# Feed-forward and gated blocks read x without the norm's root, and GpSimd scales the gate

## The diff under test

In phases 1, 4, 6 and 8 TensorE transposes x itself. The root of a row is put back later: for the gate, TensorE turns the 256 roots into a row that is the same on all partitions (`turn_scales`), ScalarE copies it to `rb` (`scales_out`), and GpSimd multiplies every summed gate tile by it; VectorE's convolution or ScalarE's silu waits for that. The up half isn't scaled: in the gated block the root enters with the factor 0.5 at the output (`half_r`), in the feed-forward it falls out in the norm of the output, whose squares are scaled by it. The squares and roots of x are made later than before, the sum of the up bank now stands before the convolution, and the transposes of the next phase stand earlier. Declarations of the new buffers and semaphores are left out below, as is the factor 1/1024 in the table of events that goes with the new squares, and the same move of `turn_x(4, 0)` at the end of the second attention.

```diff
@@ -56,6 +56,7 @@
 LEVELS = [64, 32, 16, 8, 4, 2, 1, 0]
 
 PHASES = ["na", "ffn", "ple", "da", "ffn", "ple", "glu", "mix", "glu", "ple"]
+UNSCALED = [1, 4, 6, 8]
 GAIN = [0, 8, 16, 24, 32, 40, 48, 56, 64, 72]
 G_QA, G_SUBLN, N_VEC = 80, 83, 84
 N_EARLY = 56
@@ -121,7 +122,7 @@
                 n_slab(mat, i % 2, (i // 2) * 512, 512, key)
 
     def norm_stage(ph, t):
-        if PHASES[ph] != "ple":
+        if PHASES[ph] != "ple" and ph not in UNSCALED:
             count["x"] += 2
             X[f"n{ph}.{t}"] = count["x"]
         stage(f"n{ph}.{t}", 2 if PHASES[ph] == "ple" else 0, (0, 1) * 4)
...
@@ -543,13 +547,15 @@
                     i, c = E[names[raised[0]]]
                     n, scale, squares, parts = EV[i]
                     if parts > 1:
-                        for p in range(parts - 1):
+                        for p in range(parts):
                             pool.wait_ge(sq_done, squares - parts + p + 1)
-                            link(pool.tensor_scalar(ms[:, c + p:c + p + 1], ssq[:, c + p:c + p + 1],
-                                                    ms[:, c + p - 1:c + p] if p else EPS, None, ALU.add))
-                        pool.wait_ge(sq_done, squares)
-                        link(pool.tensor_scalar(ms[:, c + parts - 1:c + parts], ssq[:, c + parts - 1:c + parts],
-                                                ms[:, c + parts - 2:c + parts - 1], None, ALU.add))
+                            so_far = ms[:, c + p - 1:c + p] if p else EPS
+                            if scale is None:
+                                link(pool.tensor_scalar(ms[:, c + p:c + p + 1], ssq[:, c + p:c + p + 1],
+                                                        so_far, None, ALU.add))
+                            else:
+                                link(pool.tensor_scalar(ms[:, c + p:c + p + 1], ssq[:, c + p:c + p + 1],
+                                                        scale, so_far, ALU.mult, ALU.add))
                         pool.tensor_tensor(rstd[:, c:c + 1], ms[:, c + parts - 1:c + parts], mhalf[:, 0:1], ALU.pow)                            .then_inc(rstd_done, 1)
                     else:
                         pool.wait_ge(sq_done, squares)
@@ -615,6 +621,12 @@
                 if ph == 6:
                     pool.dma_start(lbr, bass.AP(w["hg_lb_logits_2"].tensor, 0, [[0, P], [HGW, 2], [1, HGW]]))\
                         .then_inc(lb_loaded, 16)
+                if ph in UNSCALED:
+                    for c in range(FT):
+                        evacuated(pool, up_bank(ph, c))
+                        if c == 0:
+                            pool.wait_ge(scales_ready, UNSCALED.index(ph) + 1)
+                        pool.tensor_tensor(gsum[:, c % 2, :], gsum[:, c % 2, :], rb, ALU.mult).then_inc(gate_scaled, 1)
                 if ph == 7:
                     powers("ckv1")
 
@@ -713,7 +725,12 @@
                         act.wait_ge(acc_full, ACC[ph] + 2 * t + q + 1)
                     else:
                         act.wait_ge(down_done, B[f"down{ph}"] + FT - 1 + 2 * t + q)
-                    square_sum(junk[:, 2 * t + q, :], acc[:, 2 * t + q, :], E[f"post{ph}.{t}"][1] + q, 1.0 / 32)
+                    scale = 1.0 / 32
+                    if ph in UNSCALED:
+                        i, c = E[f"pre{ph}.{t}"]
+                        act.wait_ge(rstd_done, i + 1)
+                        scale = rstd[:, c:c + 1]
+                    square_sum(junk[:, 2 * t + q, :], acc[:, 2 * t + q, :], E[f"post{ph}.{t}"][1] + q, scale)
 
             def gates(ph, n):
                 i, c = E[f"pre{ph}.{n // 2 if n < 4 else 1}"]
@@ -727,14 +744,22 @@
                 feed(b + 5)
                 post(ph, 0)
                 feed(b + 6)
+                post(ph, 1, (0,))
+                tile_parts(ph + 1, 0, range(4))
+                post(ph, 1, (1,))
+                tile_parts(ph + 1, 0, range(4, 8))
                 pre(ph + 1, 0)
-                post(ph, 1)
-                tile_parts(ph + 1, 0, range(4))
                 pre(ph + 1, 1)
-                tile_parts(ph + 1, 0, range(4, 8))
                 tile_parts(ph + 1, 1)
 
+            def scales_out(ph):
+                act.wait_ge(scales_full, UNSCALED.index(ph) + 1)
+                act.activation(rb, acc[:, 0, 0:S], ACT.Copy).then_inc(scales_ready, 1)
+
             def gated_end(ph):
+                if ph + 1 in UNSCALED:
+                    gated_end_unscaled(ph)
+                    return
                 b = B[ph] + 1
                 gates(ph, 1)
                 pre(ph + 1, 0)
@@ -751,14 +776,26 @@
                 feed(b + 7 if ph < 9 else 0)
                 tile_parts(ph + 1, 1)
 
+            def gated_end_unscaled(ph):
+                b = B[ph] + 1
+                gates(ph, 1)
+                feed(b + 6)
+                gates(ph, 2)
+                tile_parts(ph + 1, 0, range(4))
+                gates(ph, 3)
+                pre(ph + 1, 0)
+                tile_parts(ph + 1, 0, range(4, 8))
+                gates(ph, 4)
+                pre(ph + 1, 1)
+                tile_parts(ph + 1, 1)
+                feed(b + 7)
+
             def mixer_end():
                 b = B["wo7"]
                 feed(b + 6)
+                tile_parts(8, 0)
                 pre(8, 0)
-                pre(8, 1, (0,))
-                tile_parts(8, 0, range(5))
-                pre(8, 1, (1,))
-                tile_parts(8, 0, range(5, 8))
+                pre(8, 1)
                 tile_parts(8, 1)
                 feed(b + 7)
 
@@ -955,15 +992,19 @@
                     if c == EARLY_UP and ple_next(ph):
                         full(act, G[f"pT{ph + 1}"])
                         split(aux_hi[:, 2:4, :], bank(G[f"pT{ph + 1}"], 2))
+                    if c == 0:
+                        scales_out(ph)
                     if c % 2 == 0:
-                        feed(b + 3 * j + 3)
+                        feed(b + 3 * j + (3 if c else 4))
                     if kind == "ffn":
                         act.wait_ge(conv_done, c0 + c + 1)
+                    else:
+                        act.wait_ge(gate_scaled, c0 + c + 1)
+                    if kind == "ffn":
                         act.activation(glu[:, c % 2, :], cbuf[:, c % 2, :], ACT.Gelu_apprx_tanh).then_inc(act_done, 1)
                     else:
-                        evacuated(act, g)
                         act.activation(glu[:, c % 2, :], gsum[:, c % 2, :], ACT.Silu).then_inc(act_done, 1)
-                    if c % 2 == 0:
+                    if c % 2 == 0 and c:
                         feed(b + 3 * j + 4)
                     if c >= 2:
                         act.wait_ge(down_done, d0 + c - 1)
@@ -1212,7 +1253,13 @@
                 for q in qs:
                     dve.wait_ge(sq_done, EV[i][2] - 1 + q)
                     half = slice(q * 512, (q + 1) * 512)
-                    ins = dve.tensor_tensor(xn[:, t, half], acc[:, 2 * t + q, :], gb[:, half], ALU.mult)
+                    if ph in UNSCALED:
+                        r = E[f"pre{ph}.{t}"][1]
+                        ins = dve.scalar_tensor_tensor(out=xn[:, t, half], in0=acc[:, 2 * t + q, :],
+                                                       scalar=rstd[:, r:r + 1], in1=gb[:, half],
+                                                       op0=ALU.mult, op1=ALU.mult)
+                    else:
+                        ins = dve.tensor_tensor(xn[:, t, half], acc[:, 2 * t + q, :], gb[:, half], ALU.mult)
                 if 1 in qs:
                     link(ins)
 
@@ -1244,12 +1291,12 @@
                 b = B[f"wo{ph}"]
                 feed(b + 5)
                 post(ph, 0)
-                normed(ph + 1, 0)
-                post_scaled(ph, 1)
-                tile_parts(ph + 1, 0, range(2))
+                post_scaled(ph, 1, (0,))
+                tile_parts(ph + 1, 0, range(4))
+                post_scaled(ph, 1, (1,))
+                tile_parts(ph + 1, 0, range(4, 6))
                 post_added(ph, 1)
-                tile_parts(ph + 1, 0, range(2, 8))
-                normed(ph + 1, 1)
+                tile_parts(ph + 1, 0, range(6, 8))
                 tile_parts(ph + 1, 1)
                 feed(b + 6)
 
@@ -1269,7 +1316,22 @@
                     dve.wait_ge(x_ready, 4 * 9 + 3 + (c0 > 512))
                 dve.tensor_tensor(xn[:, 1, c0:c1], x[:, 1, c0:c1], gb[:, c0:c1], ALU.mult).then_inc(out_scaled, 1)
 
+            def gated_end_unscaled(ph):
+                b = B[ph] + 1
+                add_gated(ph, 0)
+                add_gated(ph, 1)
+                feed(b + 6)
+                add_gated(ph, 2)
+                tile_parts(ph + 1, 0, range(4))
+                add_gated(ph, 3)
+                tile_parts(ph + 1, 0, range(4, 8))
+                add_gated(ph, 4)
+                tile_parts(ph + 1, 1)
+
             def gated_end(ph):
+                if ph + 1 in UNSCALED:
+                    gated_end_unscaled(ph)
+                    return
```

(85 more changed lines are left out.)

## The computation

```python
def rms_norm(x, g):
    return x * rsqrt(mean(x * x, axis=-1) + EPS) * g      # one root for each row of x

# feed-forward (phases 1 and 4): F = 2816, conv over rows with three taps and a bias, on the gate half
def conv_glu_ffn(h, w_in, conv_w, conv_b, w_out):
    gate, up = split(h @ w_in)
    return (gelu(conv3(gate, conv_w) + conv_b) * up) @ w_out
x = x + rms_norm(m, g[1])                                  # end of attention
f = conv_glu_ffn(rms_norm(x, g[2]), ...)
x = x + rms_norm(f, g[3])

# gated block (phases 6 and 8)
def swiglu(x, w_gate, w_up, w_down):
    return (silu(x @ w_gate) * (x @ w_up)) @ w_down
h = h + 0.5 * swiglu(rms_norm_2(h, ln_ffn1), w1_gate, w1_up, w1_down)
```

## The kernel as it stood

| | us |
|---|---|
| median of 3 runs | 1246.79 (1246.77 to 1249.62) |
| profiled execution, its own time | 1247.61 |
| span of the profile | 1245.9 |
| PE busy | 1214.6 (97%) |
| DVE busy | 913.1 (73%) |
| ACT busy | 670.9 (54%) |
| POOL busy | 126.3 (10%) |
| chain that ended last | PE 84%, DVE 7%, ACT 5%, issue 2% |

### Profiler output for the unedited kernel

How to read it: one execution, slowest core, us unless ns; L and a number is a source line. 1 busy time by engine, 2 the same in 40 slices (tenths; PEclk the granted TensorE clock), 3 DMA queues, 4 the chain that set the end, 5 groups by cost and what they waited for, 6 DMA issues and landing times.

```text
span 1245.9 us, 17734 instructions
## 1 busy us (share of the span) xinstructions
PE 1214.6 (97%) x6970; PEld 1053.0 (85%) x6970; DVE 913.1 (73%) x1192; ACT 670.9 (54%) x1058; POOL 126.3 (10%) x256
## 2 busy tenths in 40 slices
PE   7999999999999998999999999999999999999997
PEld 7899888888879887888888888888797888888886
DVE  6757687888866587977888778666775767666665
ACT  6656554444676776434346755444586445444445
POOL 4000310000120011000001200000107420000002
PEclk9999999999999999999999999999999999999999
DMA  8834276665445344556654465665454126555550
GB/s 246 244 135 154 101 228 203 203 203 183 156 152 170 136 153 144 180 192 204 203 203 143 155 206 199 203 203 194 137 176 169 53 87 225 182 180 177 174 201 34
DMA packets 149015, 214.51 MB, mean 172 GB/s; under 512 B 4411, under 2 KB 114429, under 8 KB 148933
## 3 DMA queue, kind: packets, MB, share of 16 engines
q1 hardware_dynamic: 145612, 205.39, 49.0%
q0 software_dynamic: 1632, 4.71, 1.5%
q10 hardware_dynamic: 1688, 3.28, 0.7%
HBM read 212.30 MB, written 1.06 MB: 171 GB/s over the span
## 4 chain that ended last, share of the span: by engine, by line
PE 84%; DVE 7%; ACT 5%; issue 2%; POOL 1%; DMA 1%; POOLq 0%; ACTq 0%; DVEq 0%
PE work L2153 23%; PE work L2156 12%; PE acc L1776 8%; PE acc L1777 8%; PE acc L1778 8%; PE work L1776 5%; PE work L1778 5%; PE work L1777 5%; PE work L1798 2%; PE work L1965 2%; ACT w_hi L677 2%; DVE hT_both L1187 1%; ACT xn L681 1%; PE acc L1941 1%; DVE w_lo L1178 1%
## 5 line engine op out<-in xcount | busy, mean ns | idle before, releaser
L1178 DVE TENSOR_TENSOR w_lo<-raw,w_hi 128x2048 fp32r<-128x2048 f32 x195 | 441.8, 2275 | 29.7 <-ACT w_hi L677 29.7
L677 ACT ACTIVATE w_hi<-raw 128x2048 fp32r<-128x2048 f32 x195 | 368.6, 1895 | 6.6 <-DMA raw<-in_na_w_qkv 6.6
L2153 PE MATMUL work<-hT_both,w_hi 128*128 128x512 f32 x1280 | 318.6, 391 | 0.0
L2153 PEld LDWEIGHTS work<-hT_both,w_hi 128*128 128x128 f32 x1280 | 235.0, 188 | 45.3
L2156 PEld LDWEIGHTS work<-hT_both,w_lo 128*128 128x128 f32 x1280 | 174.6, 190 | 12.5
L2156 PE MATMUL work<-hT_both,w_lo 128*128 128x256 f32 x1280 | 178.5, 282 | 0.0
L1776 PE MATMUL acc<-w_hi,aux_hi 128*128 128x512 f32 x400 | 158.2, 396 | 2.8 <-DVE aux_lo L1530 2.8
L1777 PE MATMUL acc<-w_lo,aux_hi 128*128 128x512 f32 x400 | 156.6, 392 | 0.0
L1778 PE MATMUL acc<-w_hi,aux_lo 128*128 128x512 f32 x400 | 155.8, 389 | 0.0
L1504 DVE TENSOR_REDUCE Z<-work 128x256 f32<-128x512 f32 x88 | 60.5, 687 | 77.6 <-PE work L2156 74.6
L548 POOL TENSOR_SCALAR ms<-ssq 128x1 f32<-128x1 f32 x30 | 17.0, 565 | 896.9 <-ACT Z L681 459.0
(11 more groups left out here) (242 smaller groups left out, 1865.1 us busy)
## 6 DMA issues: line engine op xcount, KB each, us to landing
raw<-in_ffn_w_in SPq DMA_DIRECT2D x44, 1024.0 KB, 5.7
raw<-in_ffn_w_out SPq DMA_DIRECT2D x22, 1024.0 KB, 5.1
raw<-in_w_gate SPq DMA_DIRECT2D x22, 1024.0 KB, 5.4
raw<-in_w_up SPq DMA_DIRECT2D x22, 1024.0 KB, 5.9
raw<-in_w_down SPq DMA_DIRECT2D x22, 1024.0 KB, 5.0
raw<-in_na_w_qkv SPq DMA_DIRECT2D x12, 1024.0 KB, 7.8
raw<-in_da_w_qkv SPq DMA_DIRECT2D x12, 1024.0 KB, 5.3
raw<-in_ple_w_gate SPq DMA_DIRECT2D x8, 1024.0 KB, 5.1
```

The source lines that it names most:

```text
L677: act.activation(w_hi[:, n % RING, 0:size], raw[:, n % RAW, 0:size], ACT.Copy).then_inc(hi_done, 1)
L1178: dve.tensor_tensor(w_lo[:, n % RING, 0:size], raw[:, n % RAW, 0:size], w_hi[:, n % RING, 0:size].bitcast(F32), ALU.subtract).then_inc(lo_ ...
L2153: pe.matmul(b.rearrange("p (e s) -> p e s", e=2), v[0][:, k, cols(c % 2)], hT_both[:, k, :, :], start=k == 0, stop=False)
```

## On the chip

Change in run time: +0.84%.

The kernel became slower: 1257.6 us median (1257.1 to 1258.75, 4 runs) against 1246.78 us (1246.34 to 1249.62, 4 runs). The ratio is 1.0084, 95% interval 1.0071 to 1.0097, so about +10.5 us; the spans of the two profiles differ by 10.0 us (1255.9 against 1245.9).

What follows compares the result with a forecast made beforehand. The prediction took TensorE (97% busy) to bound the kernel; -6 us removed, +3.6 us at first tiles and +4 us at feed-forward ends gave +1.6 us, shaded to +0.9: 1247.7 us, range 1242 to 1252.

Steps and rivals of the forecast that it cites:

- The multiplication hides while VectorE waits for the up bank: GpSimd's added gate multiplication, 0.95 us each, 88 times, was to run mostly while VectorE waits for the up bank.
- the first tile of a feed-forward: Row of roots, GpSimd's multiplication and the later convolution at the block's first tile add 0.9 us in each feed-forward.
- the turned roots: TensorE's turning of the roots into a row was to cost 0.3 us of TensorE in each block.
- gain forecast: Removing GpSimd's powers and VectorE's multiplication before the products: 4 us for phases 1 and 4, 1.3 phase 6, 0.7 phase 8.
- cost forecast: Added at block starts: 0.9 us per feed-forward, 0.3 us per gated block, 0.3 us turned roots per block; 3.6 us.
- The last tile of a feed-forward, 2 us each: Convolution and gelu move behind the up bank's sum, so the low part ends 2.0 us later; two blocks: 4 us.
- The sum: Over the whole kernel, -6 + 3.6 + 4 = +1.6 us, shaded to +0.9 us.

## Looking back

### Why the prediction was wrong

The main cause: GpSimd wasn't free. In phase 1 it built the bias table of a later attention from 148.2 to 159.7 us and issued a load until 160.4 us, and its first gate multiplication queued behind that. VectorE's convolution waited 8.4 us for it and TensorE's first output product 8.5 us. The change took 1257.6 us. With the table spread behind later tiles the kernel took 1250.07 us, and with the table left in place and that one multiplication given to VectorE 1249.96 us; the kernel before took 1247.75 us beside them. So two different edits that share only this take 7.5 and 7.6 us away, of a loss of about 10 us.

Point by point:

- **The multiplication hides while VectorE waits for the up bank.** Right for tiles 2 to 20 of every block, where no time was lost; it took 0.74 us, and 0.95 us had been taken. It doesn't hide in tile 1 of the two feed-forwards, where the gate sum follows two weight slabs in one piece and TensorE waited about 0.7 us also with the table moved. And it failed outright at the first tile of phase 1, where it stood behind the table.
- **The missed step: the first tile of a feed-forward.** The forecast gave it 0.9 us for the row of roots, the multiplication and the later convolution, priced by how long these take and not by when GpSimd reaches them. In phase 1 the first output product came 6.3 us late, after the wait of 8.5 us. The profile before shows what GpSimd does there: its row of eight loads, below, starts at 155.2 us, between the first gate sum (153.1 us) and the first output product (158.4 us). That GpSimd was busy for 10% of the span said nothing about this stretch.
```profile
155.23 4.32 POOL L607 DMA_DIRECT2D Z<-eb  x8 [2.25 <-DMA eb<-Z]
```
- **Clock.** Not in the forecast. Around the wait, in which TensorE had nothing to do, the granted clock was 0.80 in the stretch from 152 to 163 us and 0.76 in the one from 163 to 175 us, a mixture of 2.4 and 1.2 GHz; from 163 to 167 us it was 0.50, that is 1.2 GHz. In the kernel before it was 1.00. Tile 1's output product came 10.3 us after tile 0's; with TensorE kept busy through the wait, at 1.00, it came 8.6 us after. The Trainium skill ("TensorE: Matmul & The Clock Gate", "What's actually happening") says that the array runs at one of two rates by how busy it has lately been; the trace agrees.
- **First tiles without the table.** Here the size was near and the mechanism was not. With the table moved, the wait ahead of phase 1's first output product was 1.7 us against 0.6 us before, 1.1 us more, and 0.9 us was forecast. But multiplication and convolution were done 0.7 us before the gelu started: ScalarE copied the roots, made a weight slab of 1.9 us, which the change put ahead of the gelu (`feed(b + 3 * j + (3 if c else 4))`), and ran a table load of 1.28 us ahead of the gelu, a load that the kernel before had done while the convolution was still to come. Phase 6 shows the same ahead of the silu, and its wait grew from 0.25 to 1.71 us; in phase 4 the wait was 1.76 us before and 1.72 us after. The forecast has no term for the table load. This is read from the traces; no run tried it.
- **The terms of the sum.** They can be compared in the run with the table moved, by the shifts against the kernel before: the gain is what the first gate sum comes earlier, the cost what is lost again by tile 1, with the turned roots in it.

| us | gain forecast | gain measured | cost forecast | cost measured |
|---|---|---|---|---|
| phase 1 | 2 | 1.9 | 1.2 | 2.1 |
| phase 4 | 2 | 1.8 | 1.2 | 0.9 |
| phase 6 | 1.3 | 0.7 | 0.6 | 1.7 |
| phase 8 | 0.7 | 1.6 | 0.6 | 0.5 |
| all | 6 | 6.0 | 3.6 | 5.2 |

The gains are right in sum, but phase 6 gave less and phase 8 more than forecast. The costs were too small in phases 1 and 6. In phase 6 TensorE also waits 1.7 us for the last quarter of x ahead of the transposes, but the gate sum comes earlier all the same.
- **The last tile of a feed-forward, 2 us each.** Right in mechanism. The forecast's own times (a low part ready at 327.69 us, 2.0 us later, against a need at 328.05 us) give a wait of 1.6 us, and TensorE waited 1.5 us. With the table moved the two ends cost 3.5 us in all, against 4 us. With the convolution also put back first they gave 1.6 and 1.5 us back, of which 2.1 us showed in the time.
- **The sum.** Without the queue on GpSimd the terms add up to +1.6 us, near the +2.3 us measured with the table moved (1250.07 against 1247.75 us). Some of that is luck: costs of the first tiles 1.6 us too small stand against ends 0.5 us too large and 0.6 us that came back ahead of the mixer, a stretch that no term names and that gave nothing with the convolution put back first. The range failed by the one term that wasn't in the sum.

### What to carry to other kernels

When work moves to an engine that looks idle, read that engine's own timeline at the first use, not its share of the span: what stands ahead of it in program order is a part of the chain. The same goes for an engine whose own steps are reordered: ScalarE here ran a slab and a table load between the copy that it was given and the function that the chain needed. One-off work (a table, a late load) that was free on an idle engine has to be moved behind the first step that the busy engine waits for. In a pipelined block the steady tiles may hide a new step wholly, as tiles 2 to 20 did here, while the first and last tiles pay for it, so those are costed one by one.

### What the runs showed that was not expected

GpSimd's multiplication has two durations in the changed kernel: 0.73 to 0.76 us in 86 of 88 cases, and 1.77 us at the first tiles of phases 6 and 8, where it starts while VectorE subtracts a weight slab.
```profile
722.86 2.28 DVE L1219 TENSOR_TENSOR w_lo<-raw,w_hi 128x2048 fp32r<-128x2048 f32 x1
...
723.96 1.77 POOL L629 TENSOR_TENSOR Z<-Z 128x256 f32<-128x256 f32 x1 [5.52 <-ACT Z L757]
```
It ends at 725.73 us, 0.6 us after the slab's 725.14 us. The Trainium skill ("GPSIMD Engine Reference", "Key points") says that GpSimd shares its SBUF interfaces with VectorE and contends with VectorE instructions that have two SBUF inputs. The subtraction that writes `w_lo` is one, and the trace agrees: the multiplication took 1.0 us more. In phase 6 this wasn't what the silu waited for, since ScalarE's table load ended later:
```profile
725.63 1.28 ACT L1006 ACT_TABLE_LOAD   x1
726.92 0.42 ACT L1006 ACTIVATE Z<-Z 128x256 f32<-128x256 f32 x1
...
728.92 0.47 PE L1842 MATMUL acc<-w_hi,aux_hi 128*128 128x512 f32 x1 [1.71 <-DVE aux_lo L1590]
```
